# One block for compression and prompt attention, with the key casts ahead of the second phi layer

**Profiler page.** One profiled execution on the slowest core, in us unless ns is written; L12 is line 12 of the kernel. 1 busy time (PEld: TensorE's weight loads), 2 busy tenths in 40 slices (PEclk: granted clock), 3 DMA queues, 4 the chain that ended last, 5 costly groups with the idle time before them and its releaser, 6 DMA issues.

```text
span 1802.5 us, 35936 instructions
## 1 busy us (share of the span) xinstructions
PE 1735.9 (96%) x15660; PEld 1655.0 (92%) x15660; DVE 801.6 (44%) x1633; ACT 538.1 (30%) x913; POOL 700.7 (39%) x286
## 2 busy tenths in 40 slices
PE   6989898889999999999999999999999999999998
PEld 6977687578878999999999999999999999999998
DVE  5261885315524446644502455433356545024531
ACT  5232664336232223322211222322223222112221
POOL 2200000122222114565634565656565655345641
PEclk9989998999999999999999999999999999999999
DMA  5540520431101002222133212322222222332223
GB/s 152 126 63 24 173 95 29 136 110 49 43 19 50 4 3 75 93 71 94 54 88 98 90 62 74 101 93 72 94 86 78 80 85 59 88 106 77 63 73 95
DMA packets 159420, 140.84 MB, mean 78 GB/s; under 512 B 16186, under 2 KB 154974, under 8 KB 158878
## 3 DMA queue, kind: packets, MB, share of 16 engines
q1 hardware_dynamic: 159262, 138.53, 26.0%
HBM read 132.62 MB, written 10.02 MB: 79 GB/s over the span
## 4 chain that ended last, share of the span: by engine, by line
PE 71%; DVE 0%; POOL 0%; issue 0%; ACT 0%
PE ps L310 60%; PE ps L2062 8%; PE ps L2742 1%; PE ps L2498 0%; PE ps L2734 0%; PE ps L2725 0%; PE ps L2730 0%; PE ps L502 0%; PE ps L2569 0%; PE ps L551 0%; DVE group_norm L3104 0%; PE ps L499 0%; PE ps L500 0%; POOL p_diag L2841 0%; POOL k_by_seq L2831 0%
## 5 line engine op out<-in xcount | busy, mean ns | idle before, releaser
L271 POOL TENSOR_TENSOR w_lo<-w_raw,w_hi 128x2048 fp32r<-128x2048 f32 (+3 forms) x107 | 453.9, 4242 | 756.2 <-ACT w_hi L265 756.1
L310 PE MATMUL ps<-h_hi,w_hi 128*128 128x288 f32 x1792 | 385.0, 296 | 0.0
L310 PE MATMUL ps<-h_hi,w_lo 128*128 128x288 f32 x1792 | 384.5, 295 | 0.0
L310 PE MATMUL ps<-h_lo,w_hi 128*128 128x288 f32 x1792 | 384.3, 295 | 0.0
L265 ACT ACTIVATE w_hi<-w_raw 128x2048 fp32r<-128x2048 f32 (+3 forms) x108 | 188.4, 1744 | 481.9 <-PE ps L310 434.4
L310 PEld LDWEIGHTS ps<-h_hi,w_hi 128*128 128x128 f32 x1792 | 287.4, 188 | 0.3
L310 PEld LDWEIGHTS ps<-h_hi,w_lo 128*128 128x128 f32 x1792 | 287.2, 188 | 0.0
L310 PEld LDWEIGHTS ps<-h_lo,w_hi 128*128 128x128 f32 x1792 | 287.1, 188 | 0.0
L310 PE MATMUL ps<-g_hi,w_hi 128*128 128x288 f32 x704 | 151.6, 296 | 0.0
L310 PE MATMUL ps<-g_lo,w_hi 128*128 128x288 f32 x704 | 151.0, 295 | 0.0
L310 PE MATMUL ps<-g_hi,w_lo 128*128 128x288 f32 x704 | 151.0, 295 | 0.0
(11 more groups left out here) (511 smaller groups left out, 2946.3 us busy)
## 6 DMA issues: line engine op xcount, KB each, us to landing
w_raw<-in_ffn_up SPq DMA_DIRECT2D x44, 1024.0 KB, 5.1
w_raw<-in_ffn_down SPq DMA_DIRECT2D x16, 768.0 KB, 4.8
w_raw<-in_w_in_odd SPq DMA_DIRECT2D x12, 1024.0 KB, 5.1
w_raw<-in_ffn_down SPq DMA_DIRECT2D x16, 640.0 KB, 4.4
w_raw<-in_w_in_even SPq DMA_DIRECT2D x7, 1024.0 KB, 5.3
w_raw<-in_w_in_even SPq DMA_DIRECT2D x6, 872.0 KB, 10.0
BT<-rv SPq DMA_DIRECT2D x8, 520.0 KB, 4.0
seg<-in_cache_cmp_kv SPq DMA_DIRECT2D x32, 128.0 KB
```

What stands on the lines that cost most here:

```text
L271: pool.tensor_tensor(slab_view(wlo[slot], st), slab_view(raw[slot], st), slab_view(whi[slot], st).bitcast(F32), ALU.subtract).then_inc(w_l ...
L310: last = pe.matmul(ps[:, bank + 2 * j + half, 0:HT], w[slot][:, c:c + 128], x[:, xs + t, half * HT:(half + 1) * HT], start=(t == 0 and n = ...
```

**Old kernel.**

- median of 3 runs: 1802.03 us (1798.56 to 1810.36)
- the profiled execution's own time: 1804.27 us
- its span: 1802.5 us
- busy in the span: PE, DVE, ACT, POOL: 96%, 44%, 30%, 39%
- mean granted TensorE clock: 0.98
- 115.4 to 188.0 us, the compression block, in five stretches: PE busy: 13.76 of 20.60, 15.50 of 15.50, 9.62 of 12.10, 15.70 of 15.70, 2.46 of 8.70 us
- 188.0 to 260.0 us: PE busy: 68.10 of 72.00 us

**Task.**

```python
def nsa_rwkv_mixer(h, li, P, st):
    z = jnp.einsum('btd,de->bte', h, P['w_in_even'][li])
    q, k_c, v_c, k_s, v_s, k_w, v_w, gates, z_rwkv = jnp.split(z, offs, axis=-1)
    q = rms_norm(q.reshape(b, t, NSA_HEADS, HEAD_DIM), P['q_norm'][li])
    k_s = rms_norm(kvh(k_s), P['k_norm'][li, 1])
    k_w = rms_norm(kvh(k_w), P['k_norm'][li, 2])      # "head_scale(2)" in the kernel
    phi = (P['phi_pe'][li], P['phi_w1'][li], P['phi_w2'][li], P['k_norm'][li, 0])
    # compression: segments of keys and of values through a two-layer phi (w1, gelu, w2)
    # prompt attention: scores of q with compressed, selected and window keys, softmax, gates
    nsa = nsa_attend(q, gates, k_c, v_c, k_s, v_s, k_w, v_w, 0, 0, NSA_CHUNK, True, phi, P['rel_bias'])
    ...
    pc, ps = paged(st['cmp']), paged(st['slc'])       # rows of the pools by page number
    ...
    rw, s_t, z_last = rwkv_mix(z_rwkv, z_prev, s0, li, P)
    out = jnp.einsum('bte,ed->btd', jnp.concatenate([nsa, rw], axis=-1), P['w_out_even'][li])
```

**Patch.** The compression and the prompt attention become one block. TensorE transposes the selected and window keys before the second `hidden` and no longer after it; ScalarE casts them and VectorE subtracts ahead of `hidden(1)`'s activation in their queues. `kw_mv` moves to the place of the first two weight slots, the bias tiles `BT` to the first page tile's place, and both are loaded during the compression. `outputs(1)` comes between the first two units' scores. The transposes of the compressed keys go behind round 5, `head_scale(2)` behind round 2. SyncE reads all sixteen page numbers of a set into registers, then issues the sixteen DMAs.

```diff
-            BT = [at("BT", [128, BTW], F32, E2 + 8192 + 4 * BTW * n) for n in range(2)]
             KTc = r.take("segT", [128, 2, 8, 290])
+            BT = [at("BT", [128, BTW], F32, r.at + 4 * BTW * n) for n in range(2)]
...
-            kw_mv = [[at("kw_mv", [128, 32 + TP], F32R, MIX + 4 * 4 * T + 4 * (32 + TP) * (2 * part + g)) for g in range(2)] for part in range(2)]
+            kw_mv = [[at("kw_mv", [128, 32 + TP], F32R, RAW0 + 4 * (32 + TP) * (2 * part + g)) for g in range(2)] for part in range(2)]
...
-            def load_pages(sp, st):
-
-                for b in range(16):
-                    page = sp.value_load(pt[0:1, 16 * st + b:16 * st + b + 1], min_val=0, max_val=n_pool - 1)
+            def page_numbers(sp, st):
+                return [sp.value_load(pt[0:1, 16 * st + b:16 * st + b + 1], min_val=0, max_val=n_pool - 1) for b in range(16)]
+
+            def load_pages(sp, st, pages):
+
+                for b, page in enumerate(pages):
...
-                    load_pages(sp, 0)
+                    load_pages(sp, 0, page_numbers(sp, 0))
...
+                    pages = page_numbers(sp, 1)
                     sp.wait_ge(w_lo_ready, 6)
-                    load_pages(sp, 1)
+                    load_pages(sp, 1, pages)
...
                 @block.sync
...
+                    sp.wait_ge(gate_in, 128)
+                    sp.wait_ge(seg_a, 4)
+                    sp.wait_ge(seg_d, 4)
+                    load_bias(sp, 0)
+                    sp.wait_ge(bt_in, 16)
+                    load_bias(sp, 1)
+                    sp.wait_ge(bt_in, 32)
                     sp.wait_ge(hid_done, 2)
                     load_w1(sp, 1)
-                    sp.wait_ge(gate_in, 128)
-                    sp.wait_ge(hid_done, 4)
-                    load_bias(sp, 0)
-                    load_bias(sp, 1)
-                    sp.wait_ge(bt_in, 32)
+                    sp.wait_ge(n_done, 3)
...
                 @block.tensor
...
                     segments(4)
+                    segments(5)
                     pe.wait_ge(kc_ready, 2)
...
                         last = pe.transpose(ps[:, 7, 128 + 128 * nt:128 + 128 * nt + rws], kcn[0:rws, nt, :], ident[0:rws, 0:rws])
                     last.then_inc(kc_t, 1)
-                    segments(5)
-                    hidden(1)
                     pe.wait_ge(n_done, 3)
+                    pe.wait_ge(ev_d, 12)
+                    pe.wait_ge(ev_a, 12)
...
                             last = pe.transpose(ps[:, n, 128 * tok:128 * tok + 128], zq[:, tok, c0:c0 + 128], ident[:, :])
...
-                    outputs(1)
+                    hidden(1)
...
+                    pe.wait_ge(k_low, 2)
+                    pe.wait_ge(kc_low, 1)
+                    pe.wait_ge(kn_ready, 1)
                     for u in range(2):
                         scores(u, "selected")
                         scores(u, "others")
+                        if u == 0:
+                            outputs(1)
...
                 @block.scalar
...
-                    hidden(1)
                     act.wait_ge(seg_d, 6)
...
                                 last = act.copy(k_mv[n][0][g][64 * half:64 * half + 64, :], ps[64 * g:64 * g + 64, n, :])
...
+                    last.then_inc(kn_ready, 1)
+                    hidden(1)
...
+                    exps(0)
                     act.wait_ge(c_done, 2)
                     act.copy(vc[:, 0:2, :], ps[:, 6, 0:256].rearrange("p (a b) -> p a b", a=2))
...
                 @block.vector
...
-                    head_scale(dve, 2)
...
                             regroup(dve.tensor_copy, dve, n + 1, 1, seg_d)
+                        if n == 2:
+                            head_scale(dve, 2)
...
-                        if n == 4:
-                            dve.wait_ge(kc_t, 1)
-                            dve.tensor_copy(kcT[:, :], ps[:, 7, 128:128 + 288]).then_inc(kc_copied, 1)
-                            dve.wait_ge(kc_copied, 1)
-                    dve.wait_ge(hid_done, 4)
+                    dve.wait_ge(kc_t, 1)
+                    dve.tensor_copy(kcT[:, :], ps[:, 7, 128:128 + 288]).then_inc(kc_copied, 1)
+                    dve.wait_ge(kc_copied, 1)
+                    dve.wait_ge(seg_a, 5)
```

More of the change, by code:

```diff
@@ L977, in even_mixer @@
             gate_out, gate_in, slc_out, rel_in = sem("gate_out"), sem("gate_in"), sem("slc_out"), sem("rel_in")
+            k_low, kc_low, kn_ready = sem("k_low"), sem("kc_low"), sem("kn_ready")
             rv_ps, rv_sb, rv_out = sem("rv_ps"), sem("rv_ready"), sem("rv_out")
@@ L1338, in _, with load_group @@
                     taken(st_nsa, 2, 1, 5 * NSA_W)
+            r = Region(E2)
+            onat = r.take("onat", [128, 4, 512])
+            sS = [r.take("s_slc", [128, TP]) for _ in range(2)]
+            sW = [r.take("s_win", [128, TP]) for _ in range(2)]
+            sC = [r.take("s_cmp", [128, 32]) for _ in range(2)]
+            mx = r.take("mx", [128, 2, 3])
+            den = r.take("den", [128, 2, 3])
+            PTs = r.take("PTs", [128, 4, 128])
+            assert r.at <= TB + 4 * 2 * 8 * 290
+            r = Region(TB + 4 * 2 * 8 * 290 + 2 * 4 * BTW)
+            PTw = r.take("PTw", [128, 4, 128])
+            PTc = r.take("PTc", [32, 128])
+            s_ready, s_taken, p_ready, pt_ready, pt_act, pt_dve, o_ready, o_taken, m_ready = (sem(x) for x in (
+                "s_ready", "s_taken", "p_ready", "pt_ready", "pt_act", "pt_dve", "o_ready", "o_taken", "m_ready"))
+            KV_early = [[[at("kv_rows", [128, 4, 256], F32, place + 4096 * n) for n in range(2)] for place in (WHI0 + 4 * SLAB * g, WLO0 + 4 * SLAB * g)]
+                        for g in range(2)]
+            kvp_in = [[sem(f"kvp_in{g}{s2}") for s2 in range(2)] for g in range(4)]
+            kvw_in = [[sem(f"kvw_in{g}{s2}") for s2 in range(2)] for g in range(4)]
+            def load_group(sp, grp, K):
+                for s2 in range(2):
+                    b = 2 * grp + s2
+                    for pg in range(4):
+                        page = sp.value_load(pt[0:1, 4 * b + pg:4 * b + pg + 1], min_val=0, max_val=n_pool - 1)
+                        src = a["cache_slc_kv"][bass.ds(page, 1), 0].rearrange("o t k g d -> (o t) (k g d)")
+                        sp.dma_start(K[0][s2][:, pg, :], src).then_inc(kvp_in[grp][s2], 16)
+                    sp.dma_start(K[1][s2][:, :, :], a["cache_win_kv"][b, 0].rearrange("(t p) k g d -> p t (k g d)", p=128)).then_inc(kvw_in[grp][s2], 16)
+            on_t, on_ev, ptc_act, pts_ready, ps_ready = sem("on_t"), sem("on_ev"), sem("ptc_act"), sem("pts_ready"), sem("ps_ready")
+            U = 4 * NH
+            SBs = r.take("bias_past", [128, TP])
+            SBn = r.take("bias_new", [128, 4, NS])
+            SBc = r.take("bias_cmp", [128, 2, 128])
+            wm = r.take("wmask", [128, TS])
+            SB0 = r.at - 2048 - 1024 - 1024 - 32
+            tab_zero, tab_in = sem("tab_zero"), sem("tab_in")
             with nc.Block() as block:
@@ L1357, in _ @@
-                    sp.wait_ge(hid_done, 4)
-                    load_bias(sp, 0)
-                    load_bias(sp, 1)
-                    sp.wait_ge(bt_in, 32)
+                    sp.wait_ge(n_done, 3)
+                    for h in range(NH):
+                        if h >= 2:
+                            sp.wait_ge(s_taken, 4 * (h - 1))
+                            load_bias(sp, h)
+                            sp.wait_ge(bt_in, 16 * (h + 1))
+                        if h == 2:
+                            sp.dma_start(wm[:, :], k["wmask"]).then_inc(tab_in, 16)
+                            for s2 in range(2):
+                                sp.dma_start(SBs[64 * s2:64 * s2 + 64, :],
+                                             bass.AP(rv_dram.tensor, RV0 - TP, [[RVL, NH], [-1, TS], [1, TP]])).then_inc(tab_in, 16)
+                            sp.wait_ge(tab_zero, 1)
+                            for s2 in range(2):
+                                for grp in range(4):
+                                    c0 = TS * (2 * grp + s2)
+                                    sp.dma_start(SBn[64 * s2:64 * s2 + 64, grp, c0:c0 + TS],
+                                                 bass.AP(rv_dram.tensor, RV0, [[RVL, NH], [-1, TS], [1, TS]])).then_inc(tab_in, 16)
+                        if h == 3:
+                            load_group(sp, 0, KV_early[0])
+                        if h == 1:
+                            kv_out(sp, 768, o["slc_p"][0, 0], o["slc_s"][:, 0].rearrange("b t k g d -> b t (k g d)"), slc_out)
+                            kv_out(sp, 1024, o["win_p"][0, 0], o["win_s"][:, 0, 504:512].rearrange("b t k g d -> b t (k g d)"), slc_out)
+                            for b in range(NB):
+                                sp.dma_start(o["win_s"][b, 0, 0:504].rearrange("t k g d -> t (k g d)"),
+                                             a["cache_win_kv"][b, 0, 8:512].rearrange("t k g d -> t (k g d)")).then_inc(slc_out, 16)
@@ L1362, in _ @@
```

(207 more changed lines are left out.)

**Predicted.** The prediction took the kernel around the change as latency-bound by short work passing between TensorE, ScalarE and VectorE. Its terms, 8.8 - 1.0 - 0.7 + 1.7 = 8.8 us gained, gave 1793.0 us, within 1786.0 to 1800.0.

**After the run.** Run time went up by 0.59%.

The changed kernel takes 1817.35 us (median of 10 runs, 1812.69 to 1824.02) against 1809.4 us for the kernel before in the same runs: ratio 1.0059, 95% interval 1.004 to 1.0078. Slower by 0.6%, about 10.7 us (0.0059 x 1809.4), where 9 us less was forecast. The two medians themselves lie 7.95 us apart (0.44%), inside the same interval. The profiled execution took 1815.67 us, its span is 1813.8 us.

A forecast was written before the change was run, and what follows sets the result against it.

The forecast's parts named there:

- the page numbers gain little: SyncE's page loads: reading sixteen numbers at once holds back the first page, then releases all in one burst; no term in the sum.
- Gap between the second phi layer and the first scores: TensorE between the second phi layer's end and the first scores: 8.8 us taken out, all on the path.
- Key transposes ahead of the layer: TensorE before the second phi layer: the key transposes now delay that layer by about 1.0 us.
- Phi outputs between the first and the second scores: TensorE in the attention's start: 1.45 us of phi outputs, half counted, 0.7 us lost, as first maxima and exponentials run meanwhile.
- Scaling of the window keys moved behind the first segment copies: VectorE's queue: scaling, 0.82 us twice, goes where VectorE waits for the first phi layer; 1.7 us gained.
- Sum of all but the pages: The whole forecast gain: 8.8 - 1.0 - 0.7 + 1.7 = 8.8 us, with nothing in it for the page numbers.
- Second set of pages: Page loads of the second set: TensorE is busy with the projection meanwhile; no term in the sum.
- the burst of first pages: Strongest opposite case: 2 MB of pages delay slab 3 by ten or more us, TensorE stands; about 1806 us, no own chance.
- within 1%: Forecast outcome class for the whole kernel: time changes by no more than 1% either way; chance 0.91.
- Output copies that delay the second phi weights: Part of the opposite case: output copies started under the second phi weights' load delay it; with the burst about 1806 us.

**Why the prediction was wrong.**

The main cause: all sixteen page numbers of a set are read before the set's first DMA goes out, which put off the first page by 8.6 us, and the pages then move at a pace that issuing faster did not raise. The prediction said that the page numbers gain little and put nothing into the sum for them. That step failed, in sign and size: read ahead in the kernel before and nothing else changed, they made it 0.82% slower (0.57 to 1.08%), 14.8 of 1802.7 us; with the rest of the change and the pages one by one, the kernel was 0.42% faster (0.23 to 0.60%).

- Gap between the second phi layer and the first scores, 8.8 us: held. TensorE's first scores now follow the layer at once, and from the first GELU to the first exponential it takes 38.3 instead of 44.9 us.
- Key transposes ahead of the layer, priced at 1.0 us: mis-sized. They take 1.97 us and two smaller ones, which the prediction left out, 0.47 us, because they run where the granted clock is 0.50; behind the layer, at 1.00, the same took 1.04 and 0.34 us. The kernel before showed this too: in the 3.1 us ahead of its layer (158.3 to 161.4 us) the granted clock was 0.50.
- Phi outputs between the first and the second scores, counted as 0.7 us: not told apart in the time. The second scores start 2.35 instead of 0.92 us behind the first, the first exponential 2.23 instead of 2.03 us.
- Scaling of the window keys moved behind the first segment copies, 1.7 us: held in the trace with the pages one by one. From the compression's start to the first GELU it takes 27.8 us there, 29.8 before, and TensorE's transposes wait 0.73 instead of 2.58 us for VectorE's first segment copies. That run had also lost ScalarE's wait of 2.50 us for pages. It was not what ended last before: ScalarE's regroup was done at 129.01 us, and the transposes, which waited for VectorE, started at 130.08. So with the pages as late as before about 1.1 us of the gain would have come through, an estimate from these two times.
- Sum of all but the pages, 8.8 us: held by the run with the pages one by one, 7.6 us less (0.0042 x 1802.7), interval 4.1 to 10.8. In its trace the first exponential comes 9.9 us earlier (180.17 instead of 190.09): 6.6 us between GELU and exponential, 2.0 between the compression's start and the GELU, and 1.4 ahead of the compression, where TensorE had no wait before slab 3 (0.69 us in the kernel before). For that last part the sum has no term, so some of the agreement is luck.
- Second set of pages "while TensorE is busy with the projection": failed. The kernel before already waited 2.50 us for this set at the second regroup of segments, so a later start had nothing to hide behind. Its first DMA left at 113.55 us, 8 us later than the projection's own delay of 12.3 us accounts for, and the second regroup stood 10.03 us for it.
- The way in which the prediction let the time go to the other side, the burst of first pages pushing slab 3 (a weight slab of the projection) back and TensorE standing in front of it, is what happened in its outcome: 10.96 us of wait, and 2.9 us more put down to a granted clock that had fallen to 0.50. It was priced too low, at about 1806 us where 1817.35 were measured, and had no chance of its own: both lie in "within 1%", which had 0.91, so that this came true says nothing for the sum. Its cause is not the burst but the late first DMA. A burst whose numbers had been read during an earlier wait was done 35.4 us after its first DMA, one by one before 34.7.
- The pages' pace is why the burst could not make up what was lost at the start. While only pages move, the DMA engines are busy for 0.46 to 0.53, at 75 to 83 GB/s for the first set and 60 to 82 for the second, one by one as in a burst. Spread over 16 partitions instead of 8, the same bytes in as many DMAs moved at 127 GB/s with a share of 1.01, and the loss was gone with the numbers still read ahead (ratio 0.9932).
- Output copies that delay the second phi weights: they didn't. The layer followed the transposes without a wait.

The Trainium skill, page "DMA: Bandwidth & Descriptors", section "Why a DMA increments its semaphore by 16 and not by 1", states that a DMA is spread over the largest number of engines up to 16 that divides the slowest dimension of both its patterns. By that a page of 8 partitions gets 8 engines; the trace agrees, with shares of 0.46 to 0.53 at 8 partitions and 1.01 at 16, and with 8 and 16 packets under way at once.

**What to carry to other kernels.**

Before a queue of DMAs is issued faster, see whether it is bound by issue or by transfer. Here a mean DMA share near one half with work queued was a transfer bound, with half of the engines' time unused. Then only the first issue counted: read one number and issue one DMA, or read the numbers where the issuing engine waits anyway (with the first set one by one and the second set's numbers read during such a wait the kernel took 0.9942 of the time before). What sat in the same queue behind the burst, here a weight slab that was already just in time, paid for the late start.

**What was not expected of the hardware.**

- Sixteen register loads of page numbers in a row took 267 ns each in the median; between DMAs they took 564 ns. Reading them in a row still put off the first page by 8.6 us.
- With the burst of pages in the queue, SyncE's next small DMA was stuck 13.80 us in its issue (13.11 us in the kernel before with the numbers read ahead); with the same number of DMAs on 16 partitions it took 0.58 us.
- An 11 us stop of TensorE cost about 2.9 us beyond itself: the granted clock was 0.50 in the 4 us behind it and 0.69 in the next 4.
